# Routing: four early tiles chosen ahead of tile 6's residual, the counts product behind its logits, row numbers on the tiles' one-hots

## The diff under test

EARLY goes from T - 3 = 5 to T // 2 = 4. The choice of these tiles moves ahead of tile 6's residual on VectorE, and the constants that it reads move to the start of the block. On TensorE the ranks of the early tiles come behind tile 6's logits. The row numbers are multiplied into `O` instead of `R`.

```diff
@@ -1349,7 +1349,7 @@
         need_off = sem("need_off")
         need_slots = sem("need_slots")
 
-        EARLY = T - 3
+        EARLY = T // 2
 
         def last(a, n):
 
@@ -1498,9 +1498,9 @@
                             project(i * 2 + u, u)
                             logits(i * 2 + u - 2)
                             transposes_h2(i * 2 + u - 1, 1 - u)
+                    logits(T - 2)
                     pe.wait_ge(need_tot, 1)
                     ranks(pe, 0, EARLY).then_inc(r_psum, 1)
-                    logits(T - 2)
                     transposes_h2(T - 1, 1)
                     logits(T - 1)
 
@@ -1596,6 +1596,16 @@
                         residual(i * 2 + u, u, i + 1)
                         normalise(i * 2 + u, u, i + 1)
 
+                    link = Chain(dve, r_dve)
+                    v = nc.vector
+                    dve.wait_ge(r_iota, 2)
+                    link(v.tensor_copy(io[:], iot[:]))
+                    link(v.tensor_copy(row1[:], row1_i[:]))
+                    link(v.tensor_scalar(rv4[:], io[:, 0:NG], -1.0, float(NG), ALU.mult, ALU.add))
+                    link(v.tensor_scalar(rv8[:], io[:, 0:EPG], -1.0, float(EPG), ALU.mult, ALU.add))
+                    link(v.tensor_scalar(thr[:], io[:, 0:T - 1], 1.0, float(P), ALU.add, ALU.mult))
+                    link(v.tensor_copy(incl[:, 0, :], before[0:NE, 0:NE]))
+                    link(v.tensor_tensor(incl[:, 1, :], before[0:NE, 0:NE], ident[0:NE, 0:NE], ALU.add))
                     low_tile(0, 0, 1)
                     for k in range(KD):
                         dve.wait_ge(high_ready, k + 2)
@@ -1613,24 +1623,14 @@
                             low_tile(t + 2, u, t + KD + 3)
                             take_logits(t - 2)
                     n = T // 2 - 1
+                    dve.wait_ge(lg_ready, 1 + EARLY)
+                    choose(link, 0, EARLY)
+                    dve.sem_inc(need_tot, 1)
                     tile(n, 0)
                     take_logits(T - 4)
-                    link = Chain(dve, r_dve)
-                    v = nc.vector
-                    dve.wait_ge(r_iota, 2)
-                    link(v.tensor_copy(io[:], iot[:]))
-                    link(v.tensor_copy(row1[:], row1_i[:]))
-                    link(v.tensor_scalar(rv4[:], io[:, 0:NG], -1.0, float(NG), ALU.mult, ALU.add))
-                    link(v.tensor_scalar(rv8[:], io[:, 0:EPG], -1.0, float(EPG), ALU.mult, ALU.add))
-                    link(v.tensor_scalar(thr[:], io[:, 0:T - 1], 1.0, float(P), ALU.add, ALU.mult))
-                    link(v.tensor_copy(incl[:, 0, :], before[0:NE, 0:NE]))
-                    link(v.tensor_tensor(incl[:, 1, :], before[0:NE, 0:NE], ident[0:NE, 0:NE], ALU.add))
                     residual(T - 1, 1, n + 1)
                     take_logits(T - 3)
                     normalise(T - 1, 1, n + 1)
-                    dve.wait_ge(lg_ready, 1 + EARLY)
-                    choose(link, 0, EARLY)
-                    dve.sem_inc(need_tot, 1)
                     take_logits(T - 2)
                     dve.wait_ge(r_psum, 1)
                     place(link, 0, EARLY)
@@ -1697,7 +1697,6 @@
                     for c in range(2):
                         link(v.tensor_tensor(R[:, c, :, :], io[:].unsqueeze(1).broadcast_to([P, T, P]),
                                              last(slot[:, c, :], P), ALU.is_equal))
-                        link(v.tensor_tensor(R[:, c, :, :], R[:, c, :, :], last(row1[:, c, :], P), ALU.mult))
                     dve.wait_ge(r_psum, 4)
                     link(v.tensor_copy(off[:].rearrange("p a e -> p (a e)"), ps[:, 2, 0:2 * NE]))
                     link(v.tensor_tensor(pr32[:], M[:], off[:, 0:1, :].unsqueeze(1).broadcast_to([P, 2, T, NE]), ALU.mult))
@@ -1706,8 +1705,9 @@
                     link(v.scalar_tensor_tensor(out=eb2[:], in0=eb2[:], scalar=float(NE - 1), in1=isov[:],
                                                 op0=ALU.add, op1=ALU.mult))
                     link(v.tensor_tensor(tile_[:], ea[:], eb2[:], ALU.add))
-                    v.tensor_tensor(O[:], io[:, 0:TILES].unsqueeze(1).unsqueeze(1).broadcast_to([P, 2, T, TILES]),
-                                    last(tile_[:], TILES), ALU.is_equal).then_inc(need_slots, 1)
+                    link(v.tensor_tensor(O[:], io[:, 0:TILES].unsqueeze(1).unsqueeze(1).broadcast_to([P, 2, T, TILES]),
+                                         last(tile_[:], TILES), ALU.is_equal))
+                    v.tensor_tensor(O[:], O[:], last(row1[:], TILES), ALU.mult).then_inc(need_slots, 1)
 
                     link(v.tensor_copy(n_over[:], off[:, 1, NE - 1:NE]))
                     link(v.tensor_tensor(cmpo[:], off[:, 1:2, :].broadcast_to([P, MAX_OVER, NE]),
```

## The computation

```python
h = rms_norm(x, norm_mix_gain)
... # mixers A and B, merged by gates
x = x + merged @ w_out
h = rms_norm(x, norm_ffn_gain)
g_prob = softmax(h @ w_group + b_group);  g_top, g_idx = top_k(g_prob, 1)
e_logits = (h @ w_router + b_router).reshape(t_, 4, 8)
e_top, e_idx = top_k(e_logits[g_idx], 2)          # two experts inside the group
e_w = softmax(e_top) * g_top
for e in range(32):
    x += gates[:, e:e+1] * ((silu(h @ w_gate[e]) * (h @ w_up[e])) @ w_down[e])
```

## Where the time went without the edit

| | |
|---|---|
| time, median of 3 runs | 1447.03 us (1444.72 to 1449.73) |
| profiled execution, its own time | 1447.28 us |
| its span | 1445.5 us |
| PE / DVE / ACT / POOL busy | 1246.2 / 723.4 / 499.2 / 109.7 us |
| mean granted TensorE clock | 0.932 of full speed |
| DMA | 192.92 MB, mean 133 GB/s |

### One profiled run, no edit

How to read it: one execution, slowest core, us unless ns; L and a number is a source line. 1 busy time by engine, 2 the same in 40 slices (tenths; PEclk the granted TensorE clock), 3 DMA queues, 4 the chain that set the end, 5 groups by cost and what they waited for, 6 DMA issues and landing times. The chain is left out here.

```text
span 1445.5 us, 15276 instructions
## 1 busy us (share of the span) xinstructions
PE 1246.2 (86%) x5972; PEld 915.5 (63%) x5972; DVE 723.4 (50%) x1109; ACT 499.2 (35%) x704; POOL 109.7 (8%) x85
## 2 busy tenths in 40 slices
PE   5999988887988898889899998997379999999960
PEld 4888765665765566657566665886356666666630
DVE  4511135464445484367422224334667777777735
ACT  4422045354322533352421113331145444454500
POOL 0000000000000000000000000000113232323210
PEclk9999998999999999899999999998579999999985
DMA  5221400101000012201224222221639998999708
GB/s 194 69 102 44 137 8 22 46 7 39 1 30 15 1 40 92 73 19 55 73 73 179 73 73 117 88 73 43 267 143 355 342 356 335 360 342 367 301 33 348
DMA packets 51916, 192.92 MB, mean 133 GB/s; under 512 B 10225, under 2 KB 14594, under 8 KB 38274
## 3 DMA queue, kind: packets, MB, share of 16 engines
q1 hardware_dynamic: 40322, 166.74, 31.6%
q0 software_dynamic: 9216, 16.80, 3.1%
q10 hardware_dynamic: 2304, 8.39, 1.5%
HBM read 175.11 MB, written 33.55 MB: 144 GB/s over the span
## 5 line engine op out<-in xcount | busy, mean ns | idle before, releaser
L2012 DVE TENSOR_TENSOR wguL<-wgu,wguH 128x2048 fp32r<-128x2048 f32 x64 | 145.8, 2282 | 3.0 <-ACT wguH L1971 3.0
L1971 ACT CAST wguH<-wgu 128x2048 fp32r<-128x2048 f32 x64 | 118.7, 1905 | 20.9 <-PEq L1644 20.9
L171 PE MATMUL ps<-hH,gwH 128*128 128x512 f32 x256 | 113.1, 442 | 10.7 <-ACT gs L201 9.5
L1911 PE MATMUL ps<-wguH,hgH 128*128 128x512 f32 x256 | 113.8, 445 | 4.7 <-DVE hgL L2018 4.7
L1803 PE MATMUL ps<-wdn,avT 128*128 128x512 f32 x256 | 115.4, 593 | 1.9 <-DVE avT L2023 1.9
L171 PE MATMUL ps<-hL,gwH 128*128 128x512 f32 x256 | 104.4, 408 | 0.0
L171 PE MATMUL ps<-hH,gwL 128*128 128x512 f32 x256 | 104.4, 408 | 0.0
L1911 PE MATMUL ps<-wguL,hgH 128*128 128x512 f32 x256 | 101.1, 395 | 0.0
L1911 PE MATMUL ps<-wguH,hgL 128*128 128x512 f32 x256 | 101.1, 395 | 0.0
L1848 POOL DMA_INDIRECT y_rows<-ys,row_id x32 | 68.6, 2143 | 238.3 <-DVE ys L2037 231.5
L1803 PEld LDWEIGHTS ps<-wdn,avT 128*128 128x128 f32 x256 | 46.1, 190 | 48.3 <-issue 45.9
(11 more groups left out here) (304 smaller groups left out, 2446.4 us busy)
## 6 DMA issues: line engine op xcount, KB each, us to landing
wgu<-in_w_gate SPq DMA_DIRECT2D x32, 1024.0 KB, 9.0
wgu<-in_w_up SPq DMA_DIRECT2D x32, 1024.0 KB, 12.3
wdn<-in_w_down SPq DMA_DIRECT2D x32, 1024.0 KB, 6.8
xin<-in_x SPq DMA_DIRECT2D x16, 512.0 KB, 3.6
gw<-in_wd SPq DMA_DIRECT2D x16, 512.0 KB, 3.9
w_raw<-in_wqk SPq DMA_DIRECT2D x6, 1024.0 KB, 5.0
wv_raw<-in_wv SPq DMA_DIRECT2D x2, 2048.0 KB, 8.8
gw<-in_wd SPq DMA_DIRECT2D x16, 256.0 KB, 4.5
```

What stands on the lines that cost most here:

```text
L171: mm = pe.matmul(ps[:, bank, :], w[n % 2][:, piece], h[:, k, half * HALF:(half + 1) * HALF], start=(k == 0 and m == 0), stop=(k == KD - 1 ...
L1911: mm = pe.matmul(ps[:, 2 + u, :], x[u][:, k, :], m[:, :, k, :], start=(k == 0 and n == 0), stop=(k == KD - 1 and n == 2))
L1971: nc.scalar.copy(wguH[w % 2][:, :, ks, :], wgu[w][:, :, ks, :]).then_inc(wguH_ready, 1)
L2012: nc.vector.tensor_tensor(wguL[w][:, :, ks, :], wgu[w][:, :, ks, :], wguH[w % 2][:, :, ks, :].bitcast(F32), ALU.subtract).then_inc(wguL_re ...
```

## Timing with the edit

New time over old: 0.9949, so faster.

| | before | after |
|---|---|---|
| time, median | 1447.93 us (22 runs, 1442.89 to 1457.86) | 1439.26 us (22 runs, 1433.09 to 1449.51) |
| profiled execution, its own time | 1447.28 us | 1445.29 us |
| its span | 1445.5 us | 1443.5 us |
| PE / DVE / ACT / POOL busy | 1246.2 / 723.4 / 499.2 / 109.7 us | 1245.6 / 722.2 / 499.0 / 109.5 us |
| mean granted TensorE clock | 0.932 | 0.934 |

The ratio of the times is 0.9949, interval [0.9932, 0.9966]: 7.4 us faster (4.9 to 9.8 us, the ratio times 1447.93). The two medians lie 8.7 us apart, inside this interval. The forecast was 12.0 us.

A forecast was written before the change was run, and what follows sets the result against it. It took the serial stretch from output projection to experts as the bound: tile 7's logits, choice, slots, one-hots. −12.4 +0.4 −1.5 +0.2 +0.6 = −12.7 us, less 0.7 of gain for the first gather, gave 1435 us, range 1431.5 to 1439.5.

The forecast's parts named there:

- TensorE then goes on at once: from 998.0 logits 1.9, ranks 0.7, transposes 1.1, copy 1.0, logits 1.9: End of the router: without the wait for the choice, tile 7's logits are taken near 1004.9 instead of 1017.3, 12.4 us earlier.
- The choice hides in VectorE's idle time: Ahead of tile 6's residual: choosing four tiles takes 6.1 us against 4.86 idle; the residual comes 1.3 late, costing nothing.
- the constants ahead of the first low halves: Start of the projection on VectorE: 1.5 us of constants meet 1.5 idle, but row numbers must land first; 0.6 charged.
- The choice at the end has four tiles instead of three, +0.4: Late choice of experts on VectorE: one tile more than before, costing 0.4 us.
- Row numbers on the tiles' one-hots, −1.5, and one more tile to place, +0.2: Routing block: two 128x1024 one-hot products go, one over 128x752 comes, saving 1.5 us; placing another tile adds 0.2.
- a gather that meets more weight traffic: First gather: transfers meet it a little earlier, so 0.7 us is taken off the gain.
- a shorter routing block brings the first expert forward by all it saves but 0.7 us: Routing block to first expert: its −1.5 and +0.2 us count in full toward the time, less 0.7 for the gather.
- The loads start when the block before ends: Expert weight loads: issued when the block before ends, so they move with it; no separate size.
- The expert stage keeps its length: Experts: the stage stays as long as before, since its weight loads move with the block before.
- The rival that the weight stream sets the experts and swallows the gain: Experts, DMA above 90% busy: earlier start only lengthens waits for weights, late work costs 2 us: 1449 us; slower 0.02.

## Review

### Why the gain was 7.4 us and not 12.0

The main cause of the measured gain: TensorE no longer stands still for VectorE's choice of experts at the end of the router. Before, it waited 9.1 us for the choice of five tiles (the first 1.1 us of this it would have waited for the copy of tile 6's rows in any case); with four tiles chosen ahead of tile 6's residual the stretch from the copy of tile 6's transposed rows to the taking of tile 7's logits fell from 20.23 to 11.63 us, 8.60 us less. With only the choice put back to its old place the stretch was 16.21 us and the kernel just 3.6 us faster than before (interval 0.3 to 6.9), and TensorE waited 5.4 us for the choice again. The intervals of the two times overlap; it is the stretch, 4.6 us longer, that shows the cause. The other 4.0 of the 8.6 us came, while the choice was late, with the four tiles and TensorE's order together; the two were not tried apart.

Point by point:

- **"TensorE then goes on at once: from 998.0 logits 1.9, ranks 0.7, transposes 1.1, copy 1.0, logits 1.9": this step failed.** The order was right, the sizes were those of another clock. The forecast gave the stretch 7.9 us and a gain of 12.4; it took 11.63 and gained 8.60. The 1.87 us for the logits product was read from a row at a granted clock of 1.00, right behind the dense products of the projection. In the changed kernel the clock falls to 0.50 within tile 6's logits, so these took 3.03 us, the ranks 1.0 us from start to start of the next, the transposes 1.92 and tile 7's logits 3.63 us. With 14 products of 512 columns, of no use for the result, put into the same tail the clock stayed at 1.00, both logits took 1.97 us and the stretch 8.54 us. The kernel before had the price: behind its 9.1 us wait the same products took 3.47 and 3.63 us, and the forecast did not use these rows. The wait went and the half clock stayed: the clock fell although no pause of TensorE in this stretch was longer than 1.1 us. Whether these pauses or the products of few columns brought it down was not separated. The Trainium skill (TensorE: Matmul & The Clock Gate, section "What's actually happening") has the clock at one of two levels, 1.2 or 2.4 GHz; the traces agree, with 0.50 and 1.00 and means between them only in windows that hold a change.
- **The choice hides in VectorE's idle time: right.** It took 6.0 us (forecast 6.1) and made tile 6's residual 1.4 us later (forecast 1.3), but not the copy of tile 6's transposed rows: from the block's start to that copy it is 111.65 us with the early choice and the same with the choice put back. That is 0.62 us more than before, about what the constants ahead of the first low halves cost (0.67 us there, forecast 0.6).
- **The choice at the end has four tiles instead of three, +0.4: right**, +0.54.
- **Row numbers on the tiles' one-hots, −1.5, and one more tile to place, +0.2: right as far as the routing block goes** (−1.32), **wrong for the time.** I took 0.7 us off for a gather that meets more weight traffic; it was 1.42, all that the block had gained. With the row numbers put back on the row one-hots the block took 1.54 us more, and the first expert's transposes came 0.14 us later. What ends this stretch goes by the start of the block and not by its length, and the traces point to the ten weight loads issued at that start: from the first instruction of VectorE in the block to those transposes it is 29.2 to 29.6 us in all eight kernels, with 22.0 to 23.6 us of routing in it. The step that failed is that a shorter routing block brings the first expert forward by all it saves but 0.7 us. The loads start when the block before ends, as forecast, but that is ahead of the routing and not behind it; so time saved inside the block does not bring the end of the loads forward, and the gather waits for that. In the changed kernel the gather's queue moved no packet from the issue at 1033.65 us until 1037 us, while the loads kept the DMA engines busy for 97 to 103% of each microsecond. No run took the loads away, so this cause is read from the traces and not shown by an edit. The Trainium skill (DMA: Bandwidth & Descriptors, section "Queues, rings and completion order") says that a DMA engine takes turns between the queues that have work for it, a packet at a time. No run here shows such turns between the loads and this gather; whether its queue had work for the engines before 1037 us is not shown. Its rows are first used some 3 us after the engines cease to be full.
- **The expert stage keeps its length: shown only with a lighter weight stream.** With about a quarter of its traffic taken out of both kernels it was 311.05 and 311.15 us. With the full stream it was 323.2 us in the one profile before, and 326.0 to 332.7 us in five profiles of the changed kernel and its variants (9.5 us more in the profiled pair). Against a lasting effect of that size stand three measured gains, which go with the stages up to the first expert alone: 7.4 (4.9 to 9.8) against 7.3, 9.0 (5.2 to 12.7) against 10.4 with the extra products, 3.6 (0.3 to 6.9) against 2.7 with the choice put back. A lasting effect of some 3 us on the experts stays possible, as these intervals are no narrower.

The sum up to the first expert: +0.62 −8.60 +0.54 −1.32 +1.42 = −7.34 us, measured −7.4 (−4.9 to −9.8). That the two agree to 0.1 us is luck at this width. Of the missing 4.7 us, 3.8 are the clock and 0.7 the gather.

The order on TensorE, the ranks behind tile 6's logits, is no part of the gain once the choice is early: with it undone the same stretch took 8.61 us in a single profile, against 11.63 to 11.71 in three profiles with it. How much of this is the order and how much the moment at which the clock fell was not separated.

The rival that the weight stream sets the experts and swallows the gain was wrong for the whole. In the routing block something near it happened: there 1.3 us were swallowed, by a gather that waits behind the weight loads and not by experts that wait for weights.

### What to carry to other kernels

A duration is good only at the clock of its row. When work moves into a stretch of thin TensorE products (36 or 128 columns, with pauses for copies between them), look for rows of the same products at half clock and price it from those too, and don't assume that the wait that was removed was what held the clock down. Where a block starts a burst of transfers and ends with a small one, take the time from the burst's start to the small one's landing in two kernels: if it stays the same while the compute in between changes, compute is not what ends it. And cut long spans at common events before comparing one trace with another; here unchanged code alone moved the spans by up to 9 us.

### What the runs showed of the hardware

- The granted clock fell to half while TensorE was over 90% busy (1.82 of 2 us) with 36-column products, some 4.5 us behind the last product of 512 columns. It did so in three profiles of the changed router, but the moment varies: with the choice put back tile 6's logits still took 1.98 us when begun 3.9 us behind the previous logits' start, in the changed kernel 3.03 us at the same distance.
- Fourteen products of 512 columns put between the thin ones, about 4 us of TensorE's time, kept the granted clock at 1.00 and made the stretch 3.1 us shorter.
- Gathers that came 2.2 to 2.4 us late cost an expert 4.1 to 4.3 us, as the granted clock behind them was 0.50 for 2 us or more.
- A gather issued 1.5 us earlier into the same burst of loads was followed by its first reader 0.1 us earlier against the block's start; in both cases its queue moved its first packets between 1037 and 1038 us, some 26 us behind the block's start.
